# The delta rule's recurrence with weighted keys made ahead of it

## The diff under test

The inverse is applied to the keys, scaled by `NBE` (minus beta times the decay from the chunk's start), outside the recurrence: ScalarE scales the rows of the transposed inverse (`rows_scaled`), TensorE multiplies them with the keys, three chunks a bank, and ScalarE copies the result back (`keys_from`). In the recurrence the new values are one accumulation of inverse times values and weighted keys times state, and the residual and its buffer are gone. `keys_out` no longer scales the keys by `LC`, the decay to the chunk's end; instead ScalarE writes the new values twice, scaled for the state and unscaled for the output. The product of queries and state goes ahead of the wait for the new values. A chunk takes two steps, with three extra steps a pair, and the recurrence's weight in the merge is 21 instead of 26. The convolution input has two buffers instead of one; the keys have two instead of three, and two tables of the gates (`RB`, `CUM`) move into room that is used again later.

```diff
-        KS = Ring([QK[:, i, :, :] for i in (0, 2, 4)])
+        KS = Ring([QK[:, i, :, :] for i in (0, 2)])
-        XC = Ring([alloc("xc", 532) for _ in range(1)])
+        XC = Ring([alloc("xc", 532) for _ in range(2)])
-        RC = Ring([alloc("rc", 128) for _ in range(2)])
-        VN = Ring([alloc("vn", 128) for _ in range(2)])
+        WK = Ring([alloc("wk", 3, 128) for _ in range(2)])
+        VN = Ring([alloc("vn", 2, 128) for _ in range(2)])
...
         def scan_gdn(p):
             ST.take(p)
+            rows_scaled(p, 0)
             for c in range(9):
-                if c:
-                    PA.take(("ks", p, c))
-                    RC.take((p, c))
-                    do("scan_r", p, c)
-                    PA.give(("ks", p, c), ("r", p, c))
-                    RC.give((p, c), ("vnm", p, c))
-                    yield 1
                 PA.take(("vn", p, c))
+                PA.take(("so", p, c))
                 VN.take((p, c))
                 do("scan_v", p, c)
-                PA.give(("vn", p, c), ("vn", p, c))
+                PA.give(("vn", p, c), ("vn", p, c, 1))
...
                 yield 1
-                PA.take(("so", p, c))
+                if c in (0, 2, 5):
+                    keys_from(p, (c + 1) // 3)
+                    yield 1
...
+                if c in (0, 3):
+                    rows_scaled(p, c // 3 + 1)
                 yield 1
...
-                streams.append((scans(t), 8 * (t > 2) + 26 * (t < 10)))
+                streams.append((scans(t), 8 * (t > 2) + 21 * (t < 10)))
...
+            def keys_from(p, g):
+                w = WK.at[p, g]
+                ps = PS[clear(pe, PA, ("wk", p, g))]
+                pe.wait_ge("kout", p, g)
+                pe.wait_ge("tbs", p, g)
+                for n in range(1 if g == 0 else 0, 3):
+                    i = pe.mm(ps[:, n * 128:(n + 1) * 128], KE.at[p][:, 3 * g + n, :], w[:, n, :])
+                i.then_inc("wkm", p, g)
...
             def scan_v(p, c):
                 ps = PS[clear(pe, PA, ("vn", p, c))]
+                pe.wait_ge("bv", p, c // 3)
+                pe.wait_ge("tb", p, 5, c // 3)
+                i = pe.mm(ps[:, 0:128], TB.at[p][:, c, :], flat_pair(VD.at[p])[:, c, :], True, c == 0)
+                st = ST.at[p]
                 if c:
-                    pe.wait_ge("r", p, c)
-                else:
-                    pe.wait_ge("bv", p, 0)
-                pe.wait_ge("tb", p, 5, c // 3)
-                pe.mm(ps[:, 0:128], TB.at[p][:, c, :],
-                      RC.at[p, c] if c else flat_pair(VD.at[p])[:, 0, :]).then_inc("vnm", p, c)
+                    w = WK.at[p, c // 3]
+                    pe.wait_ge("wk", p, c // 3)
+                    pe.wait_ge("st", p, c - 1, 1)
+                    for d in range(2):
+                        i = pe.mm(ps[d * 64:d * 64 + 64, 0:128], w[:, c % 3, d * 64:d * 64 + 64], st[:, d, :],
+                                  False, True)
+                i.then_inc("vnm", p, c)
                 if c:
+                    po = PS[clear(pe, PA, ("so", p, c))]
                     pe.wait_ge("qe", p, c // 3)
                     for d in range(2):
-                        i = pe.mm(po[:, d * 64:d * 64 + 64], st[:, d, :], QE.at[p][:, c, d * 64:d * 64 + 64],
-                                  False, d == 1)
+                        pe.mm(po[:, d * 64:d * 64 + 64], st[:, d, :], QE.at[p][:, c, d * 64:d * 64 + 64],
+                              d == 0, False)
...
-            def scan_r(p, c):
-                rc = clear(dv, RC, (p, c))
-                dv.wait_ge("ksm", p, c)
-                dv.wait_ge("bv", p, c // 3)
-                dv.stt(rc, PS[PA.at["ks", p, c]][:, 0:128], NBE[:, c, p:p + 1], flat_pair(VD.at[p])[:, c, :],
-                       ALU.mult, ALU.add).then_inc("r", p, c)
...
             def keys_out(p, g):
                 ke = clear(ac, KE, p)
-                ac.wait_ge("dec_exp", 0)
                 ac.wait_ge("ktr", p, g)
-                for c in range(3 * g, 3 * g + 3):
-                    i = ac.act(ke[:, c, :], PS[PA.at["ke", p, g]][:, (c - 3 * g) * 128:(c - 3 * g + 1) * 128],
-                               ACT.Copy, scale=LC[:, c, p:p + 1])
-                i.then_inc("kout", p, g)
+                ac.copy(three(ke, g), ps3(PS[PA.at["ke", p, g]])).then_inc("kout", p, g)
+
+            def rows_scaled(p, g):
+                w = clear(ac, WK, (p, g))
+                ac.wait_ge("nbe", 0)
+                ac.wait_ge("tb", p, 5, g)
+                for n in range(1 if g == 0 else 0, 3):
+                    c = 3 * g + n
+                    i = ac.act(w[:, n, :], TB.at[p][:, c, :], ACT.Copy, scale=NBE[:, c, p:p + 1])
+                i.then_inc("tbs", p, g)
+
+            def keys_from(p, g):
+                n = 1 if g == 0 else 0
+                ac.wait_ge("wkm", p, g)
+                ac.copy(WK.at[p, g][:, n:3, :], ps3(PS[PA.at["wk", p, g]])[:, n:3, :]).then_inc("wk", p, g)
 
             def scan_v(p, c):
                 vn = clear(ac, VN, (p, c))
+                ps = PS[PA.at["vn", p, c]][:, 0:128]
+                ac.wait_ge("dec_exp", 0)
                 ac.wait_ge("vnm", p, c)
-                ac.copy(vn, PS[PA.at["vn", p, c]][:, 0:128]).then_inc("vn", p, c)
+                if c < 8:
+                    ac.act(vn[:, 0, :], ps, ACT.Copy, scale=LC[:, c, p:p + 1]).then_inc("vn", p, c, 0)
+                ac.copy(vn[:, 1, :], ps).then_inc("vn", p, c, 1)
```

More of the change, by code:

```diff
@@ L1399, in xa @@
             return (("xl", "attn0", 16, k),) + ((("metax",),) if a == 0 else ())
-        RB = alloc("rb", 9, 64)[0:16]
-        CUM = alloc("cum", 9, 64)[0:16]
         BC = alloc("bc", 9, 8)
@@ L1407, in build @@
         LB = alloc("lb", 9, 16)
-        QK = alloc("qk", 5, 9, 64)
+        QK = alloc("qk", 4, 9, 64)
         QS = Ring([QK[:, i, :, :] for i in (1, 3)])
-        KS = Ring([QK[:, i, :, :] for i in (0, 2, 4)])
+        KS = Ring([QK[:, i, :, :] for i in (0, 2)])
         VD = Ring([alloc("vd", 9, 2, 64) for _ in range(3)])
@@ L1429, in build @@
         NA = alloc("na", 2)
+        RB = alloc("rb", 9, 64)[0:16]
+        CUM = alloc("cum", 9, 64)[0:16]
         end = top[0]
         top[0] = work
-        gates_done = (("dup", 3, 1), ("nbe", 0))
+        gates_done = (("dup", 3, 1), ("nbe", 0), ("rows_out", 2))
         QE, DD, TB, KE = (Ring([alloc(n, 9, 128) for _ in range(2)], given=gates_done) for n in ("qe", "dd", "tb", "ke"))
@@ L1649, in levels_gdn @@
             QS.give(p, ("kk", p, 2), ("qe", p, 2))
+            KS.give(p, ("kk", p, 2), ("kd", p))
         def out_squares(p, g):
@@ L1687, in out_split @@
                 ZG.give(p, ("ogl", p, 1))
+        def rows_scaled(p, g):
+            WK.take((p, g))
+            do("rows_scaled", p, g)
+        def keys_from(p, g):
+            PA.take(("wk", p, g))
+            do("keys_from", p, g)
+            PA.give(("wk", p, g), ("wk", p, g))
         def scan_gdn(p):
             ST.take(p)
+            rows_scaled(p, 0)
             for c in range(9):
-                if c:
-                    PA.take(("ks", p, c))
-                    RC.take((p, c))
-                    do("scan_r", p, c)
-                    PA.give(("ks", p, c), ("r", p, c))
-                    RC.give((p, c), ("vnm", p, c))
-                    yield 1
                 PA.take(("vn", p, c))
+                PA.take(("so", p, c))
                 VN.take((p, c))
                 do("scan_v", p, c)
-                PA.give(("vn", p, c), ("vn", p, c))
+                PA.give(("vn", p, c), ("vn", p, c, 1))
+                if c % 3 == 2:
+                    WK.give((p, c // 3), ("vnm", p, c))
                 yield 1
-                PA.take(("so", p, c))
+                if c in (0, 2, 5):
+                    keys_from(p, (c + 1) // 3)
+                    yield 1
                 if c < 8:
@@ L1712, in scan_gdn @@
                         PA.give(("sn", p, c, d), ("st", p, c, d))
-                VN.give((p, c), ("sn", p, c, 1) if c < 8 else ("so", p, 8))
+                VN.give((p, c), ("so", p, c) if c else ("sn", p, 0, 1))
+                if c in (0, 3):
+                    rows_scaled(p, c // 3 + 1)
                 yield 1
@@ L1733, in scan_gdn @@
             out_squares(p, 2)
-            KS.give(p, ("ksm", p, 8))
             ST.give(p, ("so", p, 8))
@@ L2311, in scan_s @@
+                i.then_inc("vnm", p, c)
                 if c:
+                    po = PS[clear(pe, PA, ("so", p, c))]
                     pe.wait_ge("qe", p, c // 3)
                     for d in range(2):
-                        i = pe.mm(po[:, d * 64:d * 64 + 64], st[:, d, :], QE.at[p][:, c, d * 64:d * 64 + 64],
-                                  False, d == 1)
[L2316 to L2323, removed]
+                        pe.mm(po[:, d * 64:d * 64 + 64], st[:, d, :], QE.at[p][:, c, d * 64:d * 64 + 64],
+                              d == 0, False)
+            def scan_s(p, c):
+                vn = VN.at[p, c]
```

(24 more changed lines are left out.)

## The program it belongs to

```python
a = jnp.where(strict, jnp.einsum('bhnid,bhnjd->bhnij', k_beta, k) * decay, 0.0)
rhs = jnp.concatenate([v * beta[..., None], k_beta * jnp.exp(cum)[..., None]], axis=-1)
sol = lax.linalg.triangular_solve(a + eye, rhs, left_side=True, lower=True, unit_diagonal=True)
u, w = sol[..., :dv], sol[..., dv:]
attn = jnp.einsum('bhnid,bhnjd->bhnij', q, k) * decay
q_dec = q * jnp.exp(cum)[..., None]
k_dec = k * jnp.exp(cum[..., -1:] - cum)[..., None]
last = jnp.exp(cum[..., -1])

def step(state, xs):
    u_c, w_c, q_c, k_c, attn_c, last_c = xs
    v_new = u_c - jnp.einsum('bhck,bhkv->bhcv', w_c, state)
    o = jnp.einsum('bhck,bhkv->bhcv', q_c, state) + jnp.einsum('bhij,bhjv->bhiv', attn_c, v_new)
    state = state * last_c[..., None, None] + jnp.einsum('bhck,bhcv->bhkv', k_c, v_new)
    return state, o
```

## Where the time went without the edit

| what | us |
|---|---|
| time, median of 3 (3806.17 to 3812.37) | 3810.97 |
| the profiled execution's own time | 3813.86 |
| its span | 3812.1 |
| PE busy in the span | 3572.6 (94%) |
| DVE busy | 2416.3 (63%) |
| ACT busy | 1605.2 (42%) |
| POOL busy | 713.6 (19%) |
| mean granted TensorE clock | 0.969 |

### Its profile

One profiled execution on the slowest core, in us unless ns is written; L12 is line 12 of the kernel. 1 busy time (PEld: TensorE's weight loads), 2 busy tenths in 40 slices (PEclk: granted clock), 3 DMA queues, 4 the chain that ended last, 5 costly groups with the idle time before them and its releaser, 6 DMA issues. The chain is left out here.

```text
span 3812.1 us, 59044 instructions
## 1 busy us (share of the span) xinstructions
PE 3572.6 (94%) x23765; PEld 3322.8 (87%) x23765; DVE 2416.3 (63%) x4833; ACT 1605.2 (42%) x3007; POOL 713.6 (19%) x586
## 2 busy tenths in 40 slices
PE   7999999999999999999879999988899999979999
PEld 5767878999899999999778888877799989979999
DVE  6665349998768888888665666665643433455241
ACT  4555334336863333333444444442432335454141
POOL 0000004775443333332111111111000011010000
PEclk9999999999999999999889999999999999989999
DMA  3122224777889898989231222221222212112221
GB/s 122 61 67 69 92 83 132 244 237 247 262 285 343 314 350 316 342 316 345 74 77 53 64 64 64 64 64 34 73 91 93 89 35 72 62 56 88 90 95 62
DMA packets 232336, 542.17 MB, mean 142 GB/s; under 512 B 18664, under 2 KB 120552, under 8 KB 232064
## 3 DMA queue, kind: packets, MB, share of 16 engines
q1 hardware_dynamic: 128592, 355.38, 28.4%
q0 software_dynamic: 37440, 136.33, 10.1%
q10 hardware_dynamic: 66032, 46.68, 3.9%
HBM read 492.08 MB, written 46.25 MB: 141 GB/s over the span
## 5 line engine op out<-in xcount | busy, mean ns | idle before, releaser
L107 PE MATMUL bank<-Xh,wh 128*128 128x256 f32 (+3 forms) x3656 | 1208.6, 331 | 45.3 <-DVE Xl L134 21.6
L107 PE MATMUL bank<-Xl,wh 128*128 128x256 f32 (+3 forms) x3656 | 1152.0, 315 | 0.0
L107 PE MATMUL bank<-Xh,wl 128*128 128x256 f32 (+3 forms) x3656 | 1152.0, 315 | 0.0
L128 ACT ACTIVATE wh<-raw 128x1024 fp32r<-128x1024 f32 (+1 forms) x632 | 587.7, 953 | 668.1 <-PE bank L107 557.2
L134 DVE TENSOR_TENSOR wl<-raw,wh 128x1024 fp32r<-128x1024 f32 (+1 forms) x539 | 576.0, 1087 | 421.4 <-ACT wh L128 417.6
L107 PEld LDWEIGHTS bank<-Xh,wh 128*128 128x128 f32 x3656 | 705.9, 193 | 114.3 <-issue 68.9
L107 PEld LDWEIGHTS bank<-Xl,wh 128*128 128x128 f32 x3656 | 707.0, 193 | 17.1 <-issue 0.8
L107 PEld LDWEIGHTS bank<-Xh,wl 128*128 128x128 f32 x3656 | 704.3, 193 | 19.7
L134 DVE TENSOR_TENSOR H<-H,bank 128x256 f32<-128x256 f32 (+3 forms) x394 | 184.0, 471 | 331.6 <-PE bank L107 330.1
L107 PE MATMUL bank<-aah,wh 128*128 128x384 f32 x1024 | 349.9, 342 | 16.7 <-DVE wl L134 13.8
L107 PE MATMUL bank<-aal,wh 128*128 128x384 f32 x1024 | 347.4, 339 | 0.0
(11 more groups left out here) (349 smaller groups left out, 5813.1 us busy)
## 6 DMA issues: line engine op xcount, KB each, us to landing
raw<-in_u SPq DMA_DIRECT2D x128, 512.0 KB, 4.2
raw<-in_v SPq DMA_DIRECT2D x128, 512.0 KB, 5.7
raw<-in_up SPq DMA_DIRECT2D x64, 512.0 KB, 3.6
raw<-in_down SPq DMA_DIRECT2D x64, 512.0 KB, 3.5
scratch<-gb ACTq DMA_DIRECT2D x12, 2048.0 KB, 11.0
gj<-scratch SPq DMA_DIRECT2D x32, 768.0 KB, 8.1
raw<-in_w_gdn SPq DMA_DIRECT2D x48, 512.0 KB, 3.5
raw<-in_w_att SPq DMA_DIRECT2D x36, 512.0 KB, 3.5
```

What stands on the lines that cost most here:

```text
L107: return Issued(self, self.q and self.q.matmul(out, l, r, start=start, stop=stop), 1)
L128: return Issued(self, self.q.activation(out, in_, func, **kw), 1)
```

## Expected

TensorE was taken to set the pace in the recurrence, 1990 to 2690 us, with room on ScalarE and VectorE. Terms 22 + 10 + 4 + 8 - 16 gave 28 us less, so 3783 us, range 3752 to 3810 us.

## Measured

About level: a run takes 0.21% more time than it did.

The changed kernel took 3817.34 us (median, 3810.8 to 3823.99) against 3811.28 us (3806.17 to 3818.79) of the kernel before, twelve runs of each. The ratio is 1.0021, with a 95% interval of 1.0012 to 1.0031: slower by 0.2%, some 8 us. The profiled execution of the changed kernel took 3816.95 us, with a span of 3815.1 us.

A forecast was written before the change was run, and what follows sets the result against it.

The forecast's parts named there:

- Step one: In the recurrence, nearly all of TensorE's 22.3 us idle on the round trip through the residual goes: 22 us less.
- first three terms: Waits taken off: 22 us for the residual, 10 us for state and new values, 4 us by the second convolution buffer.
- Step two: In the recurrence, TensorE's waits for the state (22.8 us) and new values (7.6 us) shrink by a third: 10 us less.
- the way to the other side: New values and weighted keys queue behind ScalarE's added copies; TensorE waits as before, pays 16 us: about 3827 us, chance 0.09.
- Step three: A second convolution buffer ends ScalarE's 27.6 us of waiting for VectorE's taps, mostly hidden from TensorE: 4 us less.
- Step four: Over the recurrence's 700 us, fewer gaps leave TensorE fewer stretches at the half clock: 8 us less.
- Step five: On TensorE, one added product a chunk for the weighted keys, 64 in all, costs 16 us with lower-clock stretches.

## Looking back

### Why the prediction missed

The prediction was 3783 us, 28 us faster, in a range of 3752 to 3810 us, and the kernel became 8 us slower.

**The main cause.** The change applies the inverse to the keys ahead of the recurrence. That adds 64 products on TensorE, the engine that sets the pace, and they cost some 19 us: with these products issued twice the kernel took 3836.96 us against 3817.34 us, TensorE's busy time in the delta rule rose by 20.8 us, and its idle time stayed. The idle time that was to pay for them did not go: 88.0 us before, 85.6 us after. It moved to two new waits on ScalarE's queue: 31.6 us in eight stages for rows of the inverse that ScalarE scales, 24 us of it behind a SiLU that is itself waiting for VectorE, and 13.8 us (2.5 us before) mostly for a PSUM bank with a norm's sums, which ScalarE frees behind more such row scalings and the load of a function table. With the first group of weighted keys made in the stage before, and no less work, the kernel took 3802.76 us, 14 us less than the changed one and 0.16% (0.07 to 0.25%) below the kernel before.

**Step one, nearly all of the 22.3 us that TensorE idled for the residual (a chunk's values less its keys' product with the state, made by VectorE) goes: the wait went, the idle time did not.** The row was read rightly and is gone from the profile. What failed is the next thought, that a wait taken out of a row comes off the time. The forecast took 36 us of waits off with its first three terms, and 2.4 us of idle time went. At the head of a stage, in front of its first chunks, TensorE still ran out of work that VectorE and ScalarE had released; 3.41 us for the state's copy became 3.92 us for the scaled rows in the same stage. Some ten us later stand the 2.62 us for the bank, in five stages.

**Step two, a third off the waits for the state and for the new values, 10 us: the rows agree, the total doesn't.** State and new values fell from 22.8 + 7.6 us to 1.0 + 3.3 us, more than was forecast. But the scaled rows (31.6 us) and the norm's bank (13.8 us, 2.5 us before) took their place. The prediction named weighted keys that queue on ScalarE, with TensorE waiting as long as before, as the way to the other side, and gave slower by over 0.2% a chance of 0.09; but it put the queue down to ScalarE's own added copies, and at the head of a stage the traces show the SiLU's wait for VectorE in front. This way should have had far more: the row of the state's first copy, with six waits of up to 5.3 us, already showed that a short instruction comes late at the head of a stage, and the change put a new one there, with all of the recurrence behind it.

**Step three, the second convolution input buffer ends ScalarE's waiting for VectorE's taps, worth 4 us: it moves the waiting, and has no worth of its own.** With the buffer taken out of the changed kernel the time rose by 14 us; with the buffers and moved tables put into the kernel before alone it rose by 13 us. The first is explained: ScalarE stops 41.1 us at the copy instead of 27.1 us at the SiLU, and the scaled rows wait behind it. In the second ScalarE's stops moved in the same way, from 40.9 us at the copy to 27.9 us at the SiLU, and TensorE's idle time did not fall (88.0 us, then 92.0 us); why the time rose isn't shown.

**Step four, the clock, 8 us: right in direction, and the size isn't settled.** The mean granted clock of the section rose from 0.92 to 0.94, which is some 16 us of 807 by these rounded figures, and TensorE's busy time stayed level (1.3 us more) while the products came in. But two variants of the kernel before, one with the queries' SiLU eight steps later and one with the buffers alone, ran at 0.93 there. Against those it is some 8 us.

**Step five, the added products, 16 us: near, 19 us measured.** They were priced at 0.22 us each from a row at the full clock; doubled, each cost 0.3 us, at a mean clock of 0.93. The row was of products with 64 columns of weights and not 128, which did no harm: two of the added ones took 0.43 us, from start to the next product's start, at a granted clock of 1.00, and 0.85 us at 0.50.

**The sum** that the profiles give for the section of the delta rule: products +21 us, idle time -2 us, and the rest, some -20 us, which by the clocks is mostly the clock: -1 us. The timed runs say +8 us for the whole kernel. Most of the gap is likely the profiled execution of the kernel before, which was itself 3 to 5 us above the medians of its kernel (3813.86 us against 3811.28 and 3808.56 us). In those two variants the old recurrence kept TensorE busy 710.7 and 710.9 us in this section instead of 719.3 us. Against those the changed kernel is busy some 10 us longer (720.6 us), which with 2 us less idle time makes 8 us; this is an estimate, since both kernels differ from the kernel before. A finer division between the parts isn't shown, and that the parts don't add (22 us for the recurrence with one buffer, 13 us for the buffers, 8 us for both) says that a sum over parts has errors of this size here.

### What to carry to other kernels

When work on the engine that sets the pace is traded for fewer round trips, price the work in full and the round trips by the change in that engine's total idle time, not by the row of the wait that goes. Before a new short instruction is put on a busy in-order engine, read in the timeline what stands ahead of it at that place and what that waits for; here the same work one stage earlier was worth 14 us, more than the difference that decided between faster and slower. A second buffer moves the point at which a queue stops, and its worth depends on what stands behind that point.

### What the runs showed of the hardware

The time of one and the same kernel goes with its mean granted TensorE clock. In 23 runs of the kernel before on one chip the time fell by about 2.2 us for each 0.001 of clock (correlation -0.83): 3818.49 us at 0.967 and 3803.83 us at 0.973. A single profiled execution is one draw from that spread, which is wider than the effect of this change.

TensorE ran slower right behind some of the waits at the head of a stage. Products of the changed kernel behind the 8.65 us wait of an earlier stage, and some 3 us later:

```profile
2096.03 1.19 PE L107 MATMUL bank<-wk,ke 128*128 128x128 f32 x4 [8.65 <-ACT wk L128]
...
2097.89 0.43 PE L107 MATMUL bank<-Xl,wh 128*128 128x272 f32 x1
2098.11 0.43 PE L107 MATMUL bank<-Xh,wl 128*128 128x272 f32 x1
...
2100.39 0.29 PE L107 MATMUL bank<-Xl,wh 128*128 128x272 f32 x1
2100.52 0.28 PE L107 MATMUL bank<-Xh,wl 128*128 128x272 f32 x1
```

By the starts, a product of 272 columns took 0.22 us behind the wait and 0.13 us later. The granted clock was 0.50 from 2096.0 to 2098.5 us and 1.00 from 2100 to 2102 us, the two levels of 1.2 and 2.4 GHz. It wasn't so in every stage: behind a wait of 3.82 us the clock stayed at 1.00 for the first 1.0 us, where the same `wk` products took 0.68 us instead of 1.19 us, and was 0.50 in the 1.8 us after that. So an idle stretch can cost more than its own length.

A load of a function table took ScalarE 1.28 us. With the queries' SiLU and norm issued eight steps later, 14 of the section's 53 loads were gone.
